# Transfers over all 128 partitions, head outputs in halves, fewer norm steps and an unsplit q in a streaming encoder kernel on eight cores

### Which function is being tuned?

```python
def trunk(x, ...):                       # D = 1024, FF = 2816, 4 heads, dk 128, dv 256
    for i in range(2):
        h = rmsnorm(x, norm_mix[i])
        x = x + (gla_mixer(h) if i == 0 else shortconv_mixer(h))
        x = x + conv_ffn(rmsnorm(x, norm_ffn[i]))
    return rmsnorm(x, norm_final), states, last rows of the convolutions

def gla_mixer(h, S0):
    q, k, v, r, gdown = split(h @ w_in)
    g = log_sigmoid(gdown @ w_gate_up + b_gate) / 16
    S, o = gla_sequence(S0, q * dk ** -0.5, k, v, g)  # S_t = exp(g_t) S_(t-1) + k_t v_t, o_t = q_t S_t
    o = o * rsqrt(mean(o * o, per head) + EPS) * head_gain
    return (o * silu(r)) @ w_out, S

def shortconv_mixer(h):
    bg, cg, u = split(h @ w_in); return (bg * dwconv3(cg * u)) @ w_out

def conv_ffn(h):
    gate, up = split(dwconv3(h @ w_up) + b); return (silu(gate) * up) @ w_down
```

### What was edited?

- x_later, the earlier rows and the output y are transferred with 128 rows instead of 92 or 105; the earlier rows come in 4 transfers instead of 2.
- The norm of the input rows takes its first guess from a square root on ScalarE and one Newton step, instead of a guess by bits and three steps; the norms of the later stages keep the three steps, with two instructions each instead of three, and the first half's sum is scaled before the second arrives.
- q is one float32 product of the unsplit units 6 and 7, as r is.
- The keys' heads are taken in the order 1, 0, 2, 3; the squares of the norm factors are made by ScalarE; r waits for one clamp of the gates instead of two.
- x_later and the carried state are transferred behind unit 12 instead of 13, and no longer wait for the last `g_full`; the state lies elsewhere.
- The heads' outputs, their norm and og go by halves: heads 0 and 1 between the products of units 10 and 11, heads 2 and 3 behind them; ScalarE squares the first half ahead of rounding unit 14.
- The new states are copied out of PSUM by ScalarE and finished by VectorE in the first FFN, and stored at its eighth chunk.
- In the first products of each later stage the products with `wl` of the second unit go last.

```diff
-WHOLE = {u for ph in PHASES for u in ph.down_unit} | set(range(UR, UQ))
+STATE_OUT = FFN0.chunk_unit[8]
+WHOLE = {u for ph in PHASES for u in ph.down_unit} | set(range(UR, UV))
 SPLIT = [u for u in range(UNITS) if u not in WHOLE]
...
         load_unit(1)
         sp.dma_start(x[:, :], x_in).then_inc(sem["x_in_done"], 16)
-        for half in range(2):
-            sp.dma_start(before[0:PR, 2 * half:2 * half + 2, :],
-                         before_in[half]).then_inc(before_here[half], 16)
...
             load_unit(u)
-            if u == UO + 1:
-
-                sp.wait_ge(sem["g_full"], KT)
-                sp.dma_start(s0[:, :, :], s0_in).then_inc(sem["s0_done"], 16)
+            if u == UO:
                 sp.wait_ge(sem["ss_done"], 1)
-                sp.dma_start(x[0:R, :], x_later_in).then_inc(sem["x_in_done"], 16)
-            if u == WIDE + MORE:
+                sp.dma_start(x[:, :], x_later_in).then_inc(sem["x_in_done"], 16)
+
+                sp.wait_ge(sem["v_full"], 2)
+                sp.dma_start(s0_first[:, :, :], s0_in[:, 0:3, :]).then_inc(sem["s0_done"], 16)
+                sp.dma_start(s0_last[:, :], s0_in[:, 3, :]).then_inc(sem["s0_done"], 16)
+            if u == STATE_OUT:
                 sp.wait_ge(sem["snew_done"], 2)
                 sp.dma_start(state_out, snew[:, :, :, :]).then_inc(sem["state_saved"], 16)
...
             sp.wait_ge(sem["out_ready"], half + 1)
             sp.dma_start(y_out[:, half * BANK:(half + 1) * BANK],
-                         x[0:R, half * BANK:(half + 1) * BANK]).then_inc(sem["y_saved"], 16)
+                         x[:, half * BANK:(half + 1) * BANK]).then_inc(sem["y_saved"], 16)
         sp.wait_ge(sem["y_saved"], 32)
...
-        pe.wait_ge(sem["pre_done"], 2)
+        pe.wait_ge(sem["pre_done"], 1)
         for c in range(2):
             for j in range(2):
                 u = UR + 2 * c + j
...
-            parts(UQ + j, row_products(j, 4, P))
+            u = UQ + j
+            pe.wait_ge(landed[slot(u)], landing(u))
+            for kk in range(4):
+                mm = pe.matmul(ps[:, 4, :], xs[:, 4 * j + kk, :], raw[slot(u)][:, kk, :], start=(j == kk == 0),
+                               stop=(j == 1 and kk == 3), skip_group_check=True)
+            mm.then_inc(sem["units_used"], 1)
...
                                v[:, h * DV:(h + 1) * DV], start=True, stop=True, skip_group_check=True)
             mm.then_inc(sem["snew_full"], 1)
+        state_products(0, 0)
+        state_products(0, 1)
+        pe.wait_ge(sem["kw_done"], 1)
+        for h in range(HEADS):
+            mm = pe.transpose(ps[:, 0, h * P:(h + 1) * P], kw[:, h, :], ident[:, :])
+        mm.then_inc(sem["kw_full"], 1)
+        state_products(1, 0)
+        pe.wait_ge(job_free[0], 4)
+        pe.wait_ge(job_free[1], 4)
+        pe.wait_ge(sem["qs_done"], 1)
+        pe.wait_ge(sem["s0_done"], 32)
+        head_outputs(0)
+        state_products(1, 1)
         pe.wait_ge(sem["krows_done"], 1)
         add_states(0)
-        add_states(1)
+        head_outputs(1)
         def turn_half(stage, half):
...
         turn_half(0, 0)
-        turn_half(0, 1)
+        add_states(1)
         project(UO, range(2)).then_inc(sem["units_used"], 1)
         project(UO + 1, range(2)).then_inc(sem["units_used"], 1)
+        turn_half(0, 1)
         project(UO + 2, (0,))
...
+        def mean_square(stage):
+
+
+            cs = slice(stage, stage + 1)
+            dve.wait_ge(sem["ss_done"], 2 * stage)
+            dve.tensor_scalar(nt[0:R, cs], ss[0:R, cs], -0.5 / D, -0.5 * EPS, ALU.mult, ALU.add)
             dve.drain()
-            bits = nt[0:rows, cs].bitcast(I32)
-            dve.tensor_scalar(bits, ms[0:rows, cs].bitcast(I32), 1, None, ALU.logical_shift_right)
+            dve.wait_ge(sem["ss_done"], 2 * stage + 1)
+            return dve.scalar_tensor_tensor(out=ms[0:R, cs], in0=ss[0:R, SS_LATER:SS_LATER + 1], scalar=-0.5 / D,
+                                            in1=nt[0:R, cs], op0=ALU.mult, op1=ALU.add)
+
+        def newton(stage):
+
+            cs = slice(stage, stage + 1)
+            r, m, t = rn[0:R, cs], ms[0:R, cs], nt[0:R, cs]
+            dve.scalar_tensor_tensor(out=t, in0=r, scalar=r, in1=m, op0=ALU.mult, op1=ALU.mult)
             dve.drain()
-            dve.tensor_scalar(rn[0:rows, cs].bitcast(I32), bits, -1, ROOT_BITS, ALU.mult, ALU.add)
+            return dve.scalar_tensor_tensor(out=r, in0=t, scalar=1.5, in1=r, op0=ALU.add, op1=ALU.mult)
+
+        def inverse_norm(stage):
+
+
+            cs = slice(stage, stage + 1)
+            mean_square(stage)
+            dve.drain()
+            bits = nt[0:R, cs].bitcast(I32)
+            dve.tensor_scalar(bits, ms[0:R, cs].bitcast(I32), 0x7FFFFFFF, 1, ALU.bitwise_and, ALU.logical_shift_right)
+            dve.drain()
+            dve.tensor_scalar(rn[0:R, cs].bitcast(I32), bits, -1, ROOT_BITS, ALU.mult, ALU.add)
             for _ in range(3):
                 dve.drain()
-                ins = refined(rn[0:rows, cs], ms[0:rows, cs], nt[0:rows, cs])
+                ins = newton(stage)
             dve.drain()
             return ins
...
+        quick_inverse_norm(0, ROWS0, D, P, PT + 1)
         for t in range(PT + 1):
...
-        dve.wait_ge(sem["o_sq"], 2)
-        quick_inverse_norm(0, RN_HEAD, DV, HEADS)
-        for half in range(2):
+        ahead(9)
+        ahead(10)
+
+        def gated_heads(half):
+
+            dve.wait_ge(sem["o_sq"], half + 1)
+            quick_inverse_norm(1 + half, RN_HEAD + 2 * half, DV, P, 2)
             for h in (2 * half, 2 * half + 1):
                 ins = dve.scalar_tensor_tensor(out=og[:, h * DV:(h + 1) * DV],
-                                               in0=ps[:, B_X + h // 2, (h % 2) * DV:(h % 2 + 1) * DV],
+                                               in0=ps[:, B_X + half, (h % 2) * DV:(h % 2 + 1) * DV],
                                                scalar=rn[:, RN_HEAD + h:RN_HEAD + h + 1], in1=sr[:, h * DV:(h + 1) * DV],
                                                op0=ALU.mult, op1=ALU.mult)
             ins.then_inc(sem["og_done"], 1)
         def new_state(part):
-            old, last = ((state, WIN - 1), (s0, P - 1))[part]
-            dve.wait_ge(sem["snew_full"], part + 1)
+            last = (WIN, P)[part] - 1
+            dve.wait_ge(sem["snew_out"], part + 1)
             for h in range(HEADS):
-                ins = dve.scalar_tensor_tensor(out=snew[:, part, h, :], in0=old[:, h, :], scalar=eq[:, h, last:last + 1],
-                                               in1=ps[:, 4 * part + h // 2, (h % 2) * DV:(h % 2 + 1) * DV],
-                                               op0=ALU.mult, op1=ALU.add)
+                ins = dve.scalar_tensor_tensor(out=snew[:, part, h, :], in0=s0_head(h) if part else state[:, h, :], scalar=eq[:, h, last:last + 1],
+                                               in1=snew[:, part, h, :], op0=ALU.mult, op1=ALU.add)
             ins.then_inc(sem["snew_done"], 1)
         def add_to_x(n, half, last_unit):
...
-            dve.wait_ge(sem["ss_done"], stage + 1)
-            inverse_norm(stage, D, halves=True).then_inc(sem["rn_done"], 1)
-
+            inverse_norm(stage).then_inc(sem["rn_done"], 1)
+
+        gated_heads(0)
+        ahead(11)
         split_half(0, 0)
+        gated_heads(1)
+        ahead(UO)
         split_half(0, 1)
-        ahead(UO)
-        new_state(0)
-        ahead(UO + 1)
-        new_state(1)
-        ahead(GLA_UNITS - 2)
+        ahead(GLA_UNITS - 3)
...
+                    new_state(g - 2)
                 if kind == "z" and 2 <= g < ph.groups - 2:
                     ahead(u + 3)
             taps(ph, ph.groups - 1)
...
-            act.wait_ge(before_here[t // 2], 16)
+            if t == 2:
+                act.drain()
+                act.wait_ge(sem["gd_full"], 1)
+                for half in range(2):
+                    ins = act.copy(gd[:, cols(half)], ps[0:GDROWS, half, 0:HALFC])
+                ins.then_inc(sem["gd_out"], 1)
+            act.wait_ge(before_here[t], 16)
             act.activation((sr, squares)[t % 2][0:PR, :], before[0:PR, t, :], ACT.Square,
                            accum_out=ss[0:PR, ROWS0 + 1 + t:ROWS0 + 2 + t])
-            if t == 1:
-                act.drain()
         act.drain().then_inc(sem["ss_done"], 1)
...
-        for half in range(2):
-            ins = act.copy(gd[:, cols(half)], ps[0:GDROWS, half, 0:HALFC])
-        ins.then_inc(sem["gd_out"], 1)
+        take_root(0, ROWS0, P, PT + 1)
         act.wait_ge(sem["rbc_full"], 1)
         act.copy(rbc[:, 0:P + PR], ps[:, 4, HALFC:HALFC + P + PR])
         act.copy(rbc[:, P + PR:P + 3 * PR], ps[:, 5, HALFC:HALFC + 2 * PR])
         act.copy(rbc[:, P + 3 * PR:COLS], ps[:, 6, HALFC:HALFC + PR]).then_inc(sem["rbc_out"], 1)
...
         ins.then_inc(sem["krows_done"], 1)
-        take_states(1)
-        ahead(11)
-
-        for half in range(2):
+        def square_heads(half):
+
```

(118 more changed lines are left out.)

30 lines of the change are left out of this document (11 added, 19 removed).

### Where does the old version spend its time?

How to read it: one execution, slowest core, us unless ns; L and a number is a source line. 1 busy time by engine, 2 the same in 40 slices (tenths; PEclk the granted TensorE clock), 3 DMA queues, 4 the chain that set the end, 5 groups by cost and what they waited for, 6 DMA issues and landing times.

```text
span 435.6 us, 5060 instructions; the slowest of 8 cores (423.5 to 435.6 us)
## 1 busy us (share of the span) xinstructions
PE 395.6 (91%) x1730; PEld 262.2 (60%) x1730; DVE 304.4 (70%) x527; ACT 262.4 (60%) x423; POOL 1.4 (0%) x10
## 2 busy tenths in 40 slices
PE   1996899999998788999999999899998999999990
PEld 1996647788886555655655644566455555556630
DVE  1634688879642877997767866897669977777532
ACT  3652468963273238886677784675646777767530
POOL 1000000000000000000000000000000000000000
PEclk9997899999999689999999999999999999999997
DMA  7999269200069999999999999999999999992001
GB/s 173 316 253 336 103 199 290 91 0 2 0 219 333 342 320 362 316 339 345 345 338 342 348 334 339 325 332 347 341 340 337 342 342 321 342 361 89 2 8 36
DMA packets 17106, 111.62 MB, mean 256 GB/s; under 512 B 2022, under 2 KB 2278, under 8 KB 4318
## 3 DMA queue, kind: packets, MB, share of 16 engines
q1 hardware_dynamic: 17056, 111.10, 76.5%
q10 hardware_dynamic: 24, 0.20, 0.1%
HBM read 109.66 MB, written 1.62 MB: 255 GB/s over the span
## 4 chain that ended last, share of the span: by engine, by line
PE 65%; DVE 11%; DMA 9%; ACT 6%; SPq 3%; issue 2%; DVEq 2%; ACTq 0%
PE ps L706 20%; PE ps L409 9%; PE ps L406 9%; PE ps L405 9%; DVE wl L742 6%; DMA raw<-w_units 5%; DMA before<-x_before 4%; PE ps L520 3%; ACT wh L1113 2%; PE ps L696 2%; PE ps L480 2%; PE ps L576 2%; PE ps L578 1%; PE ps L579 1%; PE ps L558 1%
## 5 line engine op out<-in xcount | busy, mean ns | idle before, releaser
L742 DVE TENSOR_TENSOR wl<-raw,wh 128x2048 fp32r<-128x2048 f32 x67 | 152.4, 2290 | 26.4 <-ACT wh L1113 23.7
L1113 ACT ACTIVATE wh<-raw 128x2048 fp32r<-128x2048 f32 x67 | 127.4, 1909 | 30.3 <-DMA raw<-w_units 16.9
L706 PE MATMUL ps<-raw,hh 128*92 128x512 f32 x208 | 92.8, 592 | 0.0
L405 PE MATMUL ps<-wh,xh 128*92 128x512 f32 x200 | 85.5, 428 | 0.0
L406 PE MATMUL ps<-wh,xl 128*92 128x512 f32 x200 | 78.8, 394 | 0.0
L1029 DVE SCALAR_TENSOR_TENSOR y<-zp,par,y 128x92 f32<-128x92 f32 x192 | 47.8, 310 | 30.3 <-ACTq L1309 28.0
L706 PEld LDWEIGHTS ps<-raw,hh 128*92 128x92 f32 x208 | 32.8, 160 | 46.6 <-issue 44.2
L409 PE MATMUL ps<-wl,xh 128*92 128x512 f32 x200 | 54.6, 395 | 4.3 <-DVE wl L742 4.3
L409 PEld LDWEIGHTS ps<-wl,xh 128*92 128x92 f32 x200 | 31.3, 158 | 20.0 <-DVE wl L742 5.7
L406 PEld LDWEIGHTS ps<-wh,xl 128*92 128x92 f32 x200 | 31.7, 158 | 15.7 <-issue 3.8
L405 PEld LDWEIGHTS ps<-wh,xh 128*92 128x92 f32 x200 | 31.6, 158 | 15.5 <-issue 3.5
(11 more groups left out here) (188 smaller groups left out, 511.0 us busy)
## 6 DMA issues: line engine op xcount, KB each, us to landing
raw<-w_units SPq DMA_DIRECT2D x97, 1024.0 KB, 16.6
xt<-x_t SPq DMA_DIRECT2D x4, 548.0 KB, 10.1
before<-x_before SPq DMA_DIRECT2D x2, 840.0 KB, 17.4
raw<-w_units SPq DMA_DIRECT2D x4, 256.0 KB, 9.6
states<-snew SPq DMA_DIRECT2D x1, 1024.0 KB, 14.5
x<-x_rows SPq DMA_DIRECT2D x1, 512.0 KB
s<-state SPq DMA_DIRECT2D x1, 512.0 KB, 9.5
gfin<-norm_final SPq DMA_DIRECT2D x1, 512.0 KB, 16.1
```

Of the source, the lines that this page charges most:

```text
L405: pe.matmul(out, hi, wh[:, hs, blk, cut], start=first, stop=False, skip_group_check=True)
L706: mm = pe.matmul(ps[0:R, B_D + half, :], hh[:, r, f, :], raw[slot(u)][:, 2 * f + half, :], start=(g == 0 and f == 0), stop=(g == ph.groups ...
L742: dve.tensor_tensor(wl[s][:, :, :], raw[s][:, :, :], wh[:, hs, :, :].bitcast(F32), ALU.subtract).then_inc(sem["lo_done"], 1)
L1113: act.activation(wh[:, hi_slot(u), :, :], raw[slot(u)][:, :, :], ACT.Copy).then_inc(sem["hi_done"], 1)
```

### What were the times without the change?

| | |
|---|---|
| median of 3 runs | 437.9 us (437.58 to 438.86) |
| the profiled execution: its own time, its span | 437.4 us, 435.6 us |
| spans of the 8 cores | 423.5 to 435.6 us |
| busy: TensorE, VectorE, ScalarE | 395.6, 304.4, 262.4 us |
| moved by DMA | 111.62 MB, mean 256 GB/s |

### What happened to the run time?

Change in run time: -3.4%.

The changed kernel takes 422.9 us in the median of 4 runs (421.81 to 424.34), against 437.9 us for the kernel before beside it: a ratio of 0.9655, with a 95% interval of 0.9614 to 0.9695, so 15.0 us. All medians here are of the fast runs, since in some executions of any of these kernels the cores of one die or of both run at a lower clock and the time is some per cent longer. In the profiled executions the slowest core went from 435.6 to 420.0 us, the mean of the eight spans only from 429.8 to 417.7 us: the spans of before lay between 423.5 and 435.6 us, those of after lie between 413.1 and 420.0 us. So 12.1 us of the 15.6 are gained by every core on average, and 3.5 us come from cores that lie closer together.

What follows compares the result with a forecast made beforehand. TensorE was taken to bound the kernel where it matters. The terms 3.5 + 3 + 10 + 1 + 1 = 18.5 us gave 419.4 us; predicted 419 us, range 409 to 428.

Steps and rivals of the forecast that it cites:

- TensorE bounds the kernel: From about 165 us TensorE works almost without a gap, and every idle microsecond ahead of that reaches the end.
- The front: Up to r: shorter norm 1.2 us, last rows sooner 0.5 to 1, r 0.7, less low clock; 3.5 us together.
- q: 1.6 us of products less, 3 us in all: 24 split products become 8 plain ones at 3.9 us, 1.6 us less; with passes dropped on ScalarE and VectorE, 3 us.
- The head outputs: Squaring first heads before unit 14 starts the projection near 136 us, not 144; with states moved and clock kept, 10 us.
- Norms of the later stages: Shorter norms of three later stages give 1 us.
- last transfer: At the output, the last transfer needs 6 us behind its first issue; the change gives 1 us there.
- the route to a slower kernel: Halved outputs put short waits between TensorE's products at low clock, weight units come too late; 441 us, slower 0.04.

### Why was the prediction right about the sign and the size, and wrong in its parts?

**The main cause.** The whole change makes the kernel 15.0 us faster (437.9 to 422.9 us). Most of it comes from the transfers over 128 rows, which the prediction had at about 2 us: with them alone the kernel took 425.7 us against 436.7 us, 11 us less. They act at three places (times are means of the cores, rates and shares those of the slowest). The earlier rows: over 105 rows the transfers moved 255 GB/s at 20 to 32 us, over 128 rows 333 GB/s, both busy all the time, and with these rows alone changed the first product with the earlier rows came 4.4 us sooner and the kernel took 431.1 us against 438.6 us. x_later (the later rows of x, read again ahead of the output projection): over 128 rows it holds back the weight unit behind it less, TensorE's wait for the gated head outputs (og) falls from 4.4 to 1.6 us, and the first FFN starts another 3.1 us sooner. The output: from its issue to the end of the span 6.2 us over 92 rows, where it kept 0.26 of the 16 engines busy, and 3.1 us over 128 rows.

The rest of the change was not run without these transfers. On top of them it is worth 0.8% as it was made (ratios to before of 0.9735 and 0.9655, whose intervals just touch), and 8.3 us more than the transfers alone once one order of ScalarE is changed (425.7 and 417.4 us). That order was not changed in the kernel with the transfers alone, but there TensorE waits only 0.3 us for the copy in question.

**TensorE bounds the kernel, and every microsecond of its idle time in the front reaches the end.** Half right. On the mean of the cores TensorE came to the first FFN 14.5 us earlier (157.3 to 142.8 us), but the mixer's first gate product, on VectorE, came only 8.6 us earlier (285.2 to 276.6 us). The prediction had named the loss, as a possibility without a size: the weight transfers start little earlier, so their lead shrinks. The step that is missing in it is how that reaches TensorE: through ScalarE's fixed order, in which the copy of the last chunk stood behind a unit that was needed much later. With that copy taken first the kernel took 417.4 us, so the order cost about 5 us (5.5 us by the medians, 3.0 us between the mean ends of the profiled executions). Of the 5.9 us that were lost between the first FFN and the mixer, 4.2 came back by it; in what is left TensorE waits 0.9 us longer than before for the rests of units that VectorE makes (3.9 for 3.0 us), and 1.0 us for x, the rows after the addition.

**The front: 3.5 us from a shorter norm, sooner rows and less time at the low clock.** The term was mis-sized. The first product of r came 6.6 us earlier (50.7 to 44.1 us). The transfers of the earlier rows were put at 0.5 to 1 us; with the three 128-row transfers alone the diagonal product already came 4.0 us and r 5.6 us earlier. The norm was put at 1.2 us; behind the faster transfers the rest of the change brings the diagonal product 0.3 us further (35.0 to 34.7 us), since TensorE still has key products to do up to it. The norm's own steps did shrink as forecast, from 2.9 us (34.3 to 37.2 us) to 1.4 us (32.4 to 33.8 us) on the slowest cores.

**q: 1.6 us of products less, 3 us in all.** Wrong, and by its arithmetic. The prediction divided r's 15.7 us by its 32 records to price one product. A plain float32 product leaves two records, so these were 16 products, and 8 of them at the same pace are 7.8 us and not 3.9 us. Measured with q unsplit alone they took 6.5 us up to the next product, where the 24 split ones took 5.9 us, and the kernel was no faster (ratio 1.003, 0.9994 to 1.0066). The passes saved on ScalarE and VectorE ended no wait that mattered: from r's last record to the first product with the earlier rows TensorE had idled only 0.7 us, and idled 0.3 us then.

**The head outputs: 10 us.** Near: from the first product with the earlier rows to the first FFN the kernel went from 72.8 to 64.1 us, 8.7 us less. TensorE's waits for og and for x are gone, its idle time in this stretch fell from 7.3 to 1.6 us, and the clock, 0.50 at 144 to 150 us before, stayed at 1.00. The mechanism was more than the order of ScalarE that the prediction put first: with ScalarE's squares of the outputs put ahead of rounding weight unit 14, and nothing else changed, the wait for og fell from 4.7 to 0.2 us but the wait for x grew from 1.8 to 5.1 us, and the kernel took 436.4 us, a ratio of 0.999. The 128-row transfers alone, x_later among them, shortened this stretch to 70.2 us. So the rest, 6.1 us, needs the moved new states, the earlier transfers and the halves together; these weren't tried one by one. And little of it was kept: the full change is 7.1 us ahead of the 128-row transfers alone at the first FFN (142.8 and 149.9 us), and 1.3 us ahead at the mixer.

**Norms of the later stages 1 us, last transfer 1 us.** The first doesn't show by itself: from the mixer's first gate product to the issue of y the kernel went from 138.4 to 137.9 us. The second was mis-sized, 3.0 us for 1: from the issue to the end 6.2 us before and 3.2 us after.

**The sum.** 419.4 us was forecast and 422.9 us measured, inside the range of 409 to 428 us. It was near by luck in good part, because errors cancelled: the front and the tail gave more than forecast, q gave nothing, and 5.9 us between the first FFN and the mixer were given back. Up to the first FFN 16.5 us were forecast and 14.5 us came. The slowest core also gained more (15.6 us) than the mean (12.1 us), which no term of the sum had. Of the route to a slower kernel, one half, waits between the halves' products at the low clock, didn't come about: the changed kernel's clock is 1.00 from 20 to 200 us. The other half, weights too late for the earlier start, did in part: it is the wait for a unit that hadn't landed, in the first FFN.

**What stays open.** Why the packets of a transfer of 105 rows take longer; how much of four transfers instead of two is its own gain (435.1 us against 438.6 us, but no earlier end in the one profiled execution); what the head outputs' halves, the moved states and the earlier transfers are worth one by one; and what all of the change but the transfers would be worth without them.

### What carries over to other kernels?

Look at the row count of each transfer before its bytes: if a busy share is full and the GB/s low, or the share stays at a quarter, pad the tile to 128 rows; here 22% more bytes in the same stretch landed sooner. A short transfer also delays what is queued behind it. Where engines run through fixed orders, an earlier start uses up the lead of the weights, so check which lookahead stands in front of a copy that others need, and put the copy first. Count products and not records when a product is priced from a row.

### What did the runs show of the hardware?

- Transfers over 105 partitions: 255 and 236 GB/s in a stretch in which those over 128 partitions moved 333 and 329 GB/s, all with a busy share of about 1.0. The packets took longer: one of 4 KB 282 ns in the median over 105 rows and 159 ns over 128. From 12 to 40 us, with what comes before and behind, the mean of the cores was 306 GB/s with 105 rows and 334 GB/s with 128.
- A store over 92 partitions kept 0.26 of the 16 engines busy and moved 90 GB/s; over 128 partitions the share was 0.68 in a window that holds its start and its end.
- A transfer over 92 partitions in front of a weight unit, widened to 128: the wait for that unit fell from 6.7 to 4.2 us (slowest cores).
- After a pause of 4.8 us TensorE was granted a clock of 0.81 in the next 13 us, and 24 records took 12.9 us; without the pause the clock was 1.00 and they took 10.5 us.
- A plain float32 product of 128 by 512 leaves two records, 0.43 us apart, and so takes about 0.86 us (16 records in 7.03 us for 8 products, pipelined), against about 0.23 us from one split product to the next: three split products are cheaper on TensorE than one plain one.
